# Hybrid trunk layer on eight cores: attention buffers of their own, C_Q weights in another unit, and whole 128-column blocks in part of the FFN's up product

## What was changed

Three things change.

- Units and weave: the columns of C_Q go from unit 5 into unit 3 and those of M_K from unit 3 into unit 5. In WEAVE cq now stands after z.1, where two parts of mk0 stood, and mk0 is spread over later places.
- Buffers: a new buffer "spare" of 16 KB per partition takes the latent attention's keys, values and two of its three probability buffers; the third goes to rows. The frame is then free for a weight unit once mk1, its last reader, is done. FFN_SLOTS has ten buffers instead of nine, the frame first. The gate shares memory with cqs. The window load stands ahead of the second FFN unit. The key copy on POOL no longer waits for mlaq. The descriptor scratch of POOL's DMAs is set smaller.
- Up groups 0 to 7: of the four channel tiles the first is computed with whole blocks of 128 weight columns and 96 moving columns. h2T gets 30 columns of zeros per inner step for that, which POOL writes and TensorE waits for once; the four tiles lie 96 columns apart in their bank. The other tiles, and groups 8 to 10, keep strips and 66 columns.

```diff
-m1.0.3 uB:2 m1.1.1 z.0 su m2.0.3 m2.1.1 z.1 mk0:2 m1.0.4 horner.0 m1.1.2 mk0:2 m2.0.4 mk0:1 m2.1.2 mk0:2
-m1.0.5 mk0:1 m1.1.3 cq m2.0.5 css m2.1.3 bu.0 yt.0 kvss m1.1.4 bu.1 zm:1 guw.0 zm:1 m2.1.4 zm:1 gpt.0 zm m1.1.5 scan.0 rec.0.0 mk1:2
+m1.0.3 uB:2 m1.1.1 z.0 su m2.0.3 m2.1.1 z.1 cq m1.0.4 horner.0 mk0:1 m1.1.2 mk0:2 m2.0.4 mk0:1 m2.1.2 mk0:1
+m1.0.5 mk0:1 m1.1.3 mk0:2 m2.0.5 css m2.1.3 bu.0 yt.0 kvss m1.1.4 bu.1 zm:1 guw.0 zm:1 m2.1.4 zm:1 gpt.0 zm m1.1.5 scan.0 rec.0.0 mk1:2
...
+UPW = 96
+WIDE, WIDE_GROUPS = 1, 8
...
-    u[3] = np.concatenate(half(M_K) + half(S_U), 1)
+    u[3] = np.concatenate(half(S_U) + [cols(C_Q, P), cols(C_Q + P, QLORA - P)], 1)
...
-    u[U_LATE] = np.concatenate([cols(C_Q, P), cols(C_Q + P, QLORA - P), wuq.transpose(1, 0, 2).reshape(P, D), ukv, glu], 1)
+    u[U_LATE] = np.concatenate(half(M_K) + [wuq.transpose(1, 0, 2).reshape(P, D), ukv, glu], 1)
...
+        spare = sb("spare", [P, UNIT])
...
-        gate = sb("gate", [P, 2, WIN])
+        gate = cqs
...
-        late = hT[:].rearrange("p k t -> p (k t)")
+        late = spare[:]
...
-        prob = [late[0:WIN, H * L + D + L * b:H * L + D + L * b + L] for b in range(PROBS)]
+        prob = [late[0:WIN, H * L + D + L * b:H * L + D + L * b + L] for b in range(PROBS - 1)] + [rows[0:WIN, :]]
...
-        FFN_SLOTS = [S_S5, S_S5BUF, U_LATE % RING, S_GDN, S_GDN + 1, S_GDN + 2, U_OUT0 % RING, S_FRAME,
+        FFN_SLOTS = [S_FRAME, S_S5, S_S5BUF, U_LATE % RING, S_GDN, S_GDN + 1, S_GDN + 2, U_OUT0 % RING, S_SPARE,
                      (U_OUT0 + 1) % RING]
...
-        UNIT_FREE = {0: [done("k1")], 1: [done("ckv")], 2: [done("uB")], 3: [done("mk1")], 4: [done("zm")],
+        UNIT_FREE = {0: [done("k1")], 1: [done("ckv")], 2: [done("uB")], 3: [done("cq")], 4: [done("zm")],
...
-            first = {S_FRAME: [(pv_done, 2 * H)], S_S5: [(y_ps, 1)], S_S5BUF: [(y_ps, 1)]}
+            first = {S_FRAME: [done("mk1")], S_SPARE: [(pv_done, 2 * H)], S_S5: [(y_ps, 1)], S_S5BUF: [(y_ps, 1)]}
...
-                if u == U_FFN0:
+                if u == U_FFN0 + 1:
...
-                        ins = strips(bank(4 + g % 2, WIN, WIN * m), weights_at(u, L * k + P * m, P), h2T[:, k],
-                                     k == 0, k == KD - 1)
+                        w = weights_at(u, L * k + P * m, P)
+                        if m < WIDE and g < WIDE_GROUPS:
+                            ins = mm(bank(4 + g % 2, UPW, UPW * m), w, h2T[:, k], k == 0, k == KD - 1)
+                        else:
+                            ins = strips(bank(4 + g % 2, WIN, UPW * m), w, h2T[:, k, 0:WIN], k == 0, k == KD - 1)
...
-                    pool.wait_ge(*done("mlaq"))
...
+            pool.wait_ge(sc_ps, H)
+            pool.memset(h2T[:, :, WIN:], 0.0).then_inc(cols_clear, 1)
```

More of the change, by code:

```diff
@@ L303, in hybrid_core @@
         s5buf = arena[:, PAIRS * GDN:]
-        h2T = mok[:].rearrange("p a t -> p (a t)")[:, 0:KD * WIN].rearrange("p (k t) -> p k t", k=KD)
+        h2T = mok[:].rearrange("p a t -> p (a t)")[:, 0:KD * UPW].rearrange("p (k t) -> p k t", k=KD)
         up_sb = [const[:, CO["ropec"] + 4 * WIN * b:CO["ropec"] + 4 * WIN * b + 4 * WIN].rearrange("p (m t) -> p m t", m=4)
@@ L369, in hybrid_core @@
         y_sb = gkv[:].rearrange("p j t -> p (j t)")[:, JF * OWN:JF * OWN + L]
-        slots = [[ring[:, r, :]] for r in range(RING)] + [[late[:, 0:UNIT]], [rot[:], s5w[:, 0:2 * D]]]
-        slots += [[arena[:, UNIT * n:UNIT * n + UNIT]] for n in range(4)]
-        S_FRAME, S_S5, S_GDN, S_S5BUF = RING, RING + 1, RING + 2, RING + 5
-        FFN_SLOTS = [S_S5, S_S5BUF, U_LATE % RING, S_GDN, S_GDN + 1, S_GDN + 2, U_OUT0 % RING, S_FRAME,
+        slots = [[ring[:, r, :]] for r in range(RING)] + [[hT[:].rearrange("p k t -> p (k t)")[:, 0:UNIT]], [rot[:], s5w[:, 0:2 * D]]]
+        slots += [[arena[:, UNIT * n:UNIT * n + UNIT]] for n in range(4)] + [[spare[:]]]
+        S_FRAME, S_S5, S_GDN, S_S5BUF, S_SPARE = RING, RING + 1, RING + 2, RING + 5, RING + 6
+        FFN_SLOTS = [S_FRAME, S_S5, S_S5BUF, U_LATE % RING, S_GDN, S_GDN + 1, S_GDN + 2, U_OUT0 % RING, S_SPARE,
                      (U_OUT0 + 1) % RING]
@@ L393, in hybrid_core @@
             "constants_loaded", "vectors_loaded", "window_loaded", "gain_loaded", "stored"))
-        slot_loaded = [sem(f"weights_loaded{s}") for s in range(RING + 6)]
+        slot_loaded = [sem(f"weights_loaded{s}") for s in range(RING + 7)]
         first_loaded = [sem(f"first_tile_loaded{m}") for m in range(3)]
@@ L435, in hybrid_core @@
             "attention_mixed"))
-        out_done, x2_ready, x2_sq, h2_ready = (sem(n) for n in ("out_product", "x2_ready", "x2_squares", "h2_ready"))
+        out_done, x2_ready, x2_sq, h2_ready, cols_clear = (sem(n) for n in (
+            "out_product", "x2_ready", "x2_squares", "h2_ready", "columns_cleared"))
         up_done, up_scaled, up_tap, up_mid, up_conv, up_silu, g_ready, row_ps, row_ready, down_done = (
@@ L466, in hybrid_core @@
         SUB = {"misc": (0, 0), "k0": (0, 1), "v0": (0, 2), "k1": (0, 3), "v1": (1, 0), "q": (1, 1), "ckv": (1, 3),
-               "mk0": (3, 0), "mk1": (3, 1), "su": (3, 2), "zm": (4, 0), "cq": (5, 0)}
+               "mk0": (5, 0), "mk1": (5, 1), "su": (3, 0), "zm": (4, 0), "cq": (3, 2)}
         SILU = ["k0", "v0", "q", "k1", "v1"]
@@ L973, in _ @@
             pe.wait_ge(h2_ready, 2)
+            pe.wait_ge(cols_clear, 1)
             def up_group(g, u):
@@ L1625, in _ @@
                 mine = slice(4 * hf, 4 * hf + 4)
-                dve.tensor_tensor(h2T[:, mine], x2T[:, mine], V("n2", 4 * hf, 4).unsqueeze(2).broadcast_to([P, 4, WIN]),
+                dve.tensor_tensor(h2T[:, mine, 0:WIN], x2T[:, mine], V("n2", 4 * hf, 4).unsqueeze(2).broadcast_to([P, 4, WIN]),
                                   ALU.mult).then_inc(h2_ready, 1)
@@ L1632, in _ @@
                 dve.wait_ge(up_done, g + 1)
-                up = bank(4 + g % 2, 4 * WIN).rearrange("p (m t) -> p m t", m=4)[:, :, 0:WIN]
+                up = bank(4 + g % 2, 4 * UPW).rearrange("p (m t) -> p m t", m=4)[:, :, 0:WIN]
                 dve.tensor_tensor(up_sb[g % 2], up, rstd_row.unsqueeze(1).broadcast_to([P, 4, WIN]),
@@ L1792 @@
     a = {n: _np.asarray(inputs[n]) for n in _INS}
-    nc = _bacc.Bacc("TRN2", target_bir_lowering=False, num_devices=1)
+    nc = _bacc.Bacc("TRN2", target_bir_lowering=False, num_devices=1, dynamic_dma_scratch_size=1024)
     shared = {"weights": weight_units(a), "vectors": vectors(a), "gain": _np.ascontiguousarray(a["final_norm_g"][None, :])}
```

## What the kernel has to compute

```python
h = rmsnorm(x, norm1_g)
proj = h @ w_in
(a_q, a_k, a_v, a_z, a_a, a_b, m_q, m_k, m_v, c_q, c_kv, c_kr, s_u) = jnp.split(proj, offs, axis=-1)
...
x = x + jnp.concatenate([o_a, o_b, o_c, o_d], axis=-1) @ w_out
h = rmsnorm(x, norm2_g)
gate, val = jnp.split(causal_dwconv(h @ ffn_w_up, ffn_conv_w), 2, axis=-1)
return rmsnorm(x + (jax.nn.silu(gate) * val) @ ffn_w_down, final_norm_g)
```

## The kernel as it stood

| | us |
|---|---|
| times of three runs | 329.5, 330.18, 352.58 |
| median | 330.18 |
| the profiled execution | 328.85 |
| its span on the slowest core (core 5) | 327.0 |
| spans of the eight cores | 321.5 to 327.0 |
| TensorE busy on core 5 | 293.4 |
| start of the FFN's first up group | 230.6 |
| start of the last piece (final scaling) | 322.9 |

### One profiled run, no edit

How to read it: one execution, slowest core, us unless ns; L and a number is a source line. 1 busy time by engine, 2 the same in 40 slices (tenths; PEclk the granted TensorE clock), 3 DMA queues, 4 the chain that set the end, 5 groups by cost and what they waited for, 6 DMA issues and landing times.

```text
span 327.0 us, 8973 instructions; the slowest of 8 cores (321.5 to 327.0 us)
## 1 busy us (share of the span) xinstructions
PE 293.4 (90%) x3988; PEld 212.9 (65%) x3988; DVE 143.9 (44%) x354; ACT 112.2 (34%) x243; POOL 57.4 (18%) x121
## 2 busy tenths in 40 slices
PE   6799999997999999999999989999764994979993
PEld 2344644586788897587976754867664874768671
DVE  2968659732463349314247325341144022232520
ACT  3433672644513121145262393243052101121222
POOL 9400096159110002500404300000000000000000
PEclk9599999999999999999999997899999698888886
DMA  6899415060000051000000499999999999999001
GB/s 207 285 298 335 151 51 206 3 257 2 0 2 2 2 212 46 4 2 2 2 3 2 158 317 283 358 339 348 329 333 342 314 341 343 339 335 345 24 2 32
DMA packets 6405, 56.85 MB, mean 174 GB/s; under 512 B 864, under 2 KB 864, under 8 KB 2912
## 3 DMA queue, kind: packets, MB, share of 16 engines
q1 hardware_dynamic: 6368, 56.30, 50.7%
HBM read 56.03 MB, written 0.26 MB: 172 GB/s over the span
## 4 chain that ended last, share of the span: by engine, by line
PE 81%; ACT 6%; issue 6%; DVE 4%; DMA 1%; SPq 0%; ACTq 0%; DVEq 0%
PE ps L619 78%; PE ps L724 3%; DVE hT L1353 1%; DMA hT<-frame 1%; ACT arena L1038 1%; ACT L1031 1%; PE ps L690 1%; DVE gkv L1315 0%; DVE smx L1606 0%; ACT hT L1252 0%; ACT L1237 0%; ACT L1233 0%; ACT L1117 0%; ACT hT L1141 0%; ACT arena L1221 0%
## 5 line engine op out<-in xcount | busy, mean ns | idle before, releaser
L619 PE MATMUL ps<-hT,ring 128*64 128x66 f32 (+2 forms) x432 | 74.6, 351 | 3.9 <-DVE hT L1353 3.9
L619 PEld LDWEIGHTS ps<-hT,ring 128*64 128x64 f32 (+1 forms) x432 | 35.5, 155 | 32.6 <-issue 30.5
L619 PEld LDWEIGHTS ps<-arena 128*64 128x64 f32 (+1 forms) x828 | 32.9, 142 | 11.1 <-issue 8.2
L619 PE MATMUL ps<-arena 128*64 128x64 f32 (+1 forms) x828 | 37.8, 230 | 0.3 <-ACT arena L1038 0.3
L619 PE MATMUL ps<-ring,hT 128*128 128x256 f32 x128 | 30.2, 385 | 0.0
L619 PE MATMUL ps<-mok,arena 128*64 128x66 f32 x640 | 24.8, 244 | 5.6 <-issue 5.6
L619 PEld LDWEIGHTS ps<-mok,arena 128*64 128x64 f32 x640 | 24.2, 159 | 6.9 <-issue 6.5
L1285 ACT ACTIVATE magz<-const,vec 128x64 f32<-128x64 f32 x44 | 11.7, 337 | 48.4 <-DVE const L1634 48.4
L619 PEld LDWEIGHTS ps<-ring,hT 128*128 128x128 f32 x128 | 23.6, 190 | 4.9 <-issue 1.7
L1634 DVE TENSOR_TENSOR const<-ps,gate 128x264 f32<-128x264 f32 x11 | 4.8, 433 | 47.8 <-PE ps L619 39.7
L1038 ACT ACTIVATE arena<-ps 64x512 f32<-64x512 f32 x24 | 14.1, 589 | 30.5 <-PE ps L724 30.2
(11 more groups left out here) (289 smaller groups left out, 418.5 us busy)
## 6 DMA issues: line engine op xcount, KB each, us to landing
ring<-weights SPq DMA_DIRECT2D x12, 2048.0 KB, 24.4
arena<-weights SPq DMA_DIRECT2D x8, 2048.0 KB, 26.1
hT<-frame SPq DMA_DIRECT2D x8, 256.0 KB, 6.9
ring<-weights SPq DMA_DIRECT2D x4, 512.0 KB, 10.6
rot<-weights SPq DMA_DIRECT2D x2, 1024.0 KB, 20.3
s5w<-weights SPq DMA_DIRECT2D x2, 1024.0 KB, 24.6
hT<-weights SPq DMA_DIRECT2D x1, 2048.0 KB, 24.8
const<-constants SPq DMA_DIRECT2D x1, 1610.0 KB, 15.1
```

The source lines that it names most:

```text
L619: return pe.matmul(out, lhsT, rhs, start=start, stop=stop)
```

## Forecast, written ahead of the run

FFN bound by TensorE waiting for instruction blocks behind full DMA engines: seven blocks 52.4 us, the eighth 7.1, the rest 21.3 at 0.81, so -7.9 us, 321.0 profiled, 322 for a median; range 316 to 329.

## Timing with the edit

Faster: a run takes 3.1% less time than it did.

The changed kernel takes 321.11 us (median of 5; before 330.18), a ratio of 0.9686 with a 95% interval of 0.9636 to 0.9735: 3.1% faster, and 0.9 us from the forecast. The profiled execution took 319.52 us around a span of 317.6.

What follows compares the result with a forecast made beforehand.

Steps and rivals of the forecast that it cites:

- The stops are instruction blocks behind full DMA engines, about 7.1 us each: FFN: TensorE stops every 256 instructions for its next block, queued behind weights; 7.1 us per block, 16.0 us of stops.
- The wide tiles hide in the stops and save a block: Up groups 0 to 7: +0.99 us each, +7.9 us in all, hidden in waiting blocks; one block, 7.1 us, less to fetch.
- the change between strips and blocks: Up groups with a wide tile: going from strips to 128-column blocks was charged nothing.
- The DMA engines done about 288, the output weights out at about 127 and 167 us: Weight stream: earlier output weights take 4.2 MB from the crowded stretch; DMA engines done about 288 us, not 303.
- In this run the clock began to fall to 0.81 at 284 to 286 us and stayed there; I take that again: FFN's end: the rest takes 21.3 us at 0.81, last down part ends at 313.3 us; chance 0.42.
- my own sum: FFN counted block by block; with no lower clock it ends at 309.8 us, 319 us in all, chance 0.12.
- The half clock: Rival 2, FFN's waiting blocks: wide tiles bring clock 0.50, some 26 us, about 348 us; chance 0.11; 0.50 a sign of wrong.
- two cases of the clock: FFN's end: 0.81 about where it was, 322 us, chance 0.42; or no lower clock, 319 us, chance 0.12.
- Rival 1: FFN: more work per block brings 0.81 at its start; end at 318, 327 us for a median; chance 0.18.
- mk0 and cq, -0.3 us within ±0.9: Woven order before the FFN: cq (1.97 us) changes places with two parts of mk0 (1.88 us); -0.3 us, bounds -0.9 to +0.9.
- I took the FFN to start 0.3 us earlier: FFN's start: TensorE begins about 230.3 us instead of 230.64.
- Longer blocks: Rival 4, FFN: blocks take 8 us throughout, the eight end 6 us later, 328 us; chance 0.09.

Runs made afterwards that it cites:

- e4: The changed kernel with 32 useless records (16 one-column strip products) put in right before the FFN's first wait; profiled execution 319.87 us.
- e1: The changed kernel with no wide tile, every up tile strips again; 329.59 us, ratio 0.9979 to the kernel before.
- e8: The changed kernel, wide tiles kept, with every FFN unit loading only a quarter of its weights; FFN 72.6 us on each of cores 0 to 3.
- e5: The changed kernel with the wide tile as strips over half of the contraction; times not comparable, FFN 81.9 and 77.1 us on cores 0 and 1.
- e7: The changed kernel without wide tiles, every FFN unit loading only a quarter of its weights; FFN 63.7 us on core 3, 74.8 and 76.5 on cores 0 and 1.
- e3: The changed kernel with 66 instead of 96 moving columns in the wide tiles; 318.79 us, ratio 0.9629 to the kernel before.
- e11: The changed kernel run again, nothing altered; 321.31 us, ratio 0.9675 to the kernel before.
- e9: The changed kernel without wide tiles, with a short TensorE pause ahead of up groups 2 to 9; ratio 0.9992 to the kernel before.
- e2: The kernel before with only the wide tiles and their 30 cleared columns added; 323.24 us, ratio 0.9797 to the kernel before.
- e6: The changed kernel with 66 moving columns and wide tiles in only the first four up groups; 325.46 us, its one comparable time.

## Afterwards

### Why the prediction came out, step by step

*The stops are instruction blocks behind full DMA engines, about 7.1 us each.* Right: e4 moves a stop along with the instructions, e1 shows 7.26 and 7.25 us, and e8 has no stop where the DMA engines are not full.

*The wide tiles hide in the stops and save a block.* Right: e5, with 11.7 us less work and as few instructions, has no shorter FFN on the two cores without 0.81 (mean 79.5 us, after 80.0). The term was too small: 1.11 us a group and not 0.99, 8.9 us in all (e8 against e7's core 3) and not 7.9. What I charged at nothing, the change between strips and blocks, is the difference.

*The DMA engines done about 288, the output weights out at about 127 and 167 us.* Right: 290 us, with no break in the stream. The timeline of the sync queue answers to the earlier trace rows; the first row is both output units, the second the later of them alone:

```profile
126.93 38.17 SPq L607 DMA_DIRECT2D ring<-weights  x2
...
164.78 0.33 SPq L607 DMA_DIRECT2D ring<-weights  x1
```

*"In this run the clock began to fall to 0.81 at 284 to 286 us and stayed there; I take that again."* **This step failed.** On none of the profile's eight cores did it fall. By my own sum the last down part then ends at 309.8 us, and the FFN is 79.5 us long; core 5 took 83.6. That sum is 71 us of work and 8.5 us of waiting at the borders. The bare work is 72.6 us (e8); the dearer wide groups are 1.0 us of the difference. The half clock, which I had listed as a sign of being wrong, came twice on this core. In its timeline:

```profile
251.97 3.42 PE L623 MATMUL ps<-mok,ring 128*64 128x66 f32 x58 [2.21 <-issue]
...
286.43 5.11 PE L623 MATMUL ps<-hT,gkv 128*64 128x512 f32 x16
```

The same 58 records at clock 1.00, in e3's timeline, also on core 5:

```profile
256.01 1.91 PE L623 MATMUL ps<-mok,ring 128*64 128x66 f32 x58 [1.69 <-issue]
```

That is 1.5 us, and the down part lost as much (the one at 298.79 us takes 3.65). 72.6 + 3.0 leaves 8.0 us for the borders, where my sum has 8.5 and the waits view counts 6.8 as stops. So that 322 came out so close is luck in part: on this core the clock that was not lost at 0.81 was lost at 0.50, and the work was larger. The range holds since the forecast's path is a real one, as e11 shows, and its two cases of the clock lie 3 us apart.

*What the clock means for the change.* I treated 0.81 as given from outside, the same before and after, and so priced the wide tiles by the block alone. e1, e5, e7 and e9 against e2 and e8 show that plain strips bring it on some pair in each profile, and eight wide groups hardly ever. I put some 2 us of the 8.5 between e1 and the changed kernel down to that. Rival 1, that more work per block brings 0.81 early, has the sign reversed: it came early in e1, with the wide tiles taken out.

*mk0 and cq, -0.3 us within ±0.9.* Missed by 0.65 us, inside its bounds: +0.35.

*Before and behind the FFN.* I took the FFN to start 0.3 us earlier; on core 5 it is 2.4 (228.24 against 230.64), but over eight cores it starts at 229.6 after and 229.0 before. The slowest core of one execution had luck here, not the change. From the end of the last down part to the end of the span it is 5.8 us, as before.

*The other rivals.* Half clock: it came, at a cost of 3.0 us on core 5, where eight would have cancelled the gain. Longer blocks: not throughout. Over all eight cores, single blocks up to 288 us that end in a stop of more than 1 us have a median of 7.0 us before (32 blocks, 6.4 to 8.9) and of 7.3 us in e1 (21 blocks, 6.7 to 9.0).

Not settled: which pair falls to 0.81 in an execution, and what in the wide tile's stream keeps it away. Pauses of e9's size, fewer instructions and the DMA load are ruled out as the whole answer; no run here isolates the stream.

### What to carry to other kernels

When TensorE stops for no semaphore, count the records between the stops; if it is always the same number, the instruction stream is the bound there, and a form with fewer, longer instructions is nearly free until its work fills the block. Take away the crowd on the DMA engines in an experiment before you price such a change: what is free beside the crowd (here 8.9 us) is paid in full without it. And a granted clock below 1.00 is not a constant of the kernel that may be carried from one profile to a changed one: look at all cores, and at more than one execution.

### What the runs showed of the hardware

The level 0.81 comes to pairs of neighbouring cores. In each profile with it, both cores of a pair reach it within 2 us of one another (before: 0/1 at 283 us, 4/5 and 6/7 at 285; e1: 0/1 and 4/5; e6: 6/7; e7 and e11: 0/1; e5 and e9: 2/3). The other pair of the die can go with it, as 4/5 and 6/7 did before, or be spared, as in e1, e6 and e11, and in e7 at 1.00 through 63.05 us of busy TensorE in 64. By the Trainium skill ("TensorE: Matmul & The Clock Gate", Part 1) 13/16 of the clock is granted to a whole die, once three of its cores run dense matmuls. The level is the same here, but in e1 and e7 it is on two cores of a die whose four all ran dense strips.

Whole 128-column f32 blocks took 1.06 us for 8 records whether they streamed 66 or 96 columns. A tile of them takes 1.90 us, and one in strips 3.74 / 4 = 0.94 with twice the instructions. Changing between the two forms cost some 0.15 us per group.
